# Streaming encoder step on 8 cores: another order of the first loads and projections, decode keys and values in full f32 by column groups

**Profiler page.** The page is one execution under the profiler, slowest core; times in us unless marked ns, Lnnn a source line. Parts: engine busy times, 40 slices in busy tenths (PEclk is TensorE's granted clock), DMA queues, the critical chain, the costliest instruction groups (busy, mean ns, idle before and its releaser), DMA issues.

```text
span 601.0 us, 10018 instructions; the slowest of 8 cores (596.7 to 601.0 us)
## 1 busy us (share of the span) xinstructions
PE 576.3 (96%) x3923; PEld 520.4 (87%) x3923; DVE 362.7 (60%) x725; ACT 278.4 (46%) x535; POOL 119.6 (20%) x119
## 2 busy tenths in 40 slices
PE   2989999999999999999999999999999999999994
PEld 1987878878787878789879899999999999999994
DVE  3885736575767476625344448599878554355464
ACT  4975423333352444312265457466544344353663
POOL 0504230505040404000003315313222010010013
PEclk9999799999999999999999999999999999999998
DMA  8864602020202020201206506276666666656501
GB/s 212 255 212 121 178 0 71 1 71 2 72 1 71 1 71 0 73 1 58 109 1 212 175 1 235 90 272 179 190 187 180 179 189 183 185 177 186 168 2 71
DMA packets 26206, 69.77 MB, mean 116 GB/s; under 512 B 2752, under 2 KB 11624, under 8 KB 25264
## 3 DMA queue, kind: packets, MB, share of 16 engines
q1 hardware_dynamic: 26160, 69.14, 37.6%
HBM read 67.37 MB, written 1.86 MB: 115 GB/s over the span
## 4 chain that ended last, share of the span: by engine, by line
PE 87%; DVE 4%; DMA 4%; ACT 2%; POOL 1%; issue 1%; SPq 0%; DVEq 0%; POOLq 0%; ACTq 0%
PE bank L100 24%; PE bank L102 24%; PE bank L101 24%; PE state_sums L995 3%; DMA group_raw<-w_group 2%; PE bank L1055 1%; DMA slab_raw<-slabs 1%; PE bank L933 1%; PE bank L934 1%; POOL x_sq L641 1%; DVE group_lo L1210 1%; DMA x_raw<-x_pre 1%; PE bank L1066 1%; PE bank L900 1%; PE bank L970 1%
## 5 line engine op out<-in xcount | busy, mean ns | idle before, releaser
L1428 DVE TENSOR_TENSOR slab_lo<-slab_raw,slab_hi 128x1024 fp32r<-128x1024 f32 x76 | 105.0, 1396 | 19.4 <-ACT slab_hi L840 19.4
L100 PE MATMUL bank<-kv_hi,x_hi 128*128 128x512 f32 x272 | 111.7, 411 | 0.0
L102 PE MATMUL bank<-kv_hi,x_lo 128*128 128x512 f32 x272 | 108.0, 397 | 0.0
L101 PE MATMUL bank<-kv_lo,x_hi 128*128 128x512 f32 x272 | 107.9, 397 | 0.0
L840 ACT ACTIVATE slab_hi<-slab_raw 128x1024 fp32r<-128x1024 f32 x82 | 85.3, 1053 | 40.0 <-DMA slab_raw<-slabs 39.7
L100 PE MATMUL bank<-h_hi,slab_hi 128*128 128x260 f32 x320 | 90.6, 283 | 0.2 <-DVE h_lo L1445 0.2
L102 PE MATMUL bank<-h_hi,slab_lo 128*128 128x260 f32 x320 | 90.3, 282 | 0.0
L101 PE MATMUL bank<-h_lo,slab_hi 128*128 128x260 f32 x320 | 90.2, 282 | 0.0
L641 POOL TENSOR_TENSOR x_sq<-x_sq 128x512 f32<-128x512 f32 (+3 forms) x32 | 50.2, 1569 | 175.5 <-ACT x_sq L694 156.2
L102 PE MATMUL bank<-u_hi,slab_lo 128*128 128x260 f32 x256 | 72.3, 283 | 0.0
L100 PE MATMUL bank<-u_hi,slab_hi 128*128 128x260 f32 x256 | 72.3, 282 | 0.0
(11 more groups left out here) (323 smaller groups left out, 1093.9 us busy)
## 6 DMA issues: line engine op xcount, KB each, us to landing
slab_raw<-slabs SPq DMA_DIRECT2D x82, 512.0 KB, 4.9
x_raw<-x_pre SPq DMA_DIRECT2D x14, 512.0 KB, 5.6
group_raw<-w_group SPq DMA_DIRECT2D x6, 1024.0 KB, 8.5
kv_raw<-w_kv SPq DMA_DIRECT2D x8, 512.0 KB, 11.2
x_raw_main<-x_main SPq DMA_DIRECT2D x2, 520.0 KB, 7.7
x_raw<-x_main SPq DMA_DIRECT2D x2, 520.0 KB, 4.9
x_now<-x_main SPq DMA_DIRECT2D x1, 1040.0 KB, 9.8
y<-x_now SPq DMA_DIRECT2D x4, 260.0 KB, 2.3
```

The lines of the kernel that those rows point to most:

```text
L100: pe.matmul(out, w_hi, x_hi, start=first, stop=False)
L101: pe.matmul(out, w_hi, x_lo, start=False, stop=False)
L102: return pe.matmul(out, w_lo, x_hi, start=False, stop=last)
L1428: dve.tensor_tensor(slab_lo[n % RING][:], slab_raw[n % RING][:], slab_hi[n % RING][:], ALU.subtract).then_inc(slab_lo_made, 1)
```

**Timings so far.**

- median of 3 runs: 602.59 us (602.38 to 603.98)
- profiled execution: 603.46 us, span 601.0 us on the slowest core
- busy share PE / DVE / ACT / POOL: 96% / 60% / 46% / 20%
- mean granted TensorE clock of the cores: 0.991 to 0.996
- PE's waits on the slowest core: for split weights: 13.5 us in 3, the longest 11.3
- for the sum of squares on POOL; for nothing shown: 2.2 us in 2; 1.2 us in 1
- PE busy, of the last 11 us (590 to 601): 3.45 us

**Task.**

```
h = rmsnorm(x, g_mix); q_m, k_m, v_m, o_m, i, f, q_a, k_a, v_a = split(h @ w_in)
h_m = sigmoid(o_m) * rmsnorm(mlstm(q_m, k_m, v_m, i, f))   # 4 heads of 128, state carried over the tokens
o_a = window attention(q_a, k_a, v_a)                      # 8 query / 2 key heads, window 128, sinks, ALiBi
x += concat(h_m, o_a) @ w_out
x += square(relu(rmsnorm(x, g_mlp) @ w_up)) @ w_down
x += sigmoid(rmsnorm(x, g_ple) @ w_ple_gate) * (p @ w_ple_proj)
y = rmsnorm(x, g_final)
```

**Patch.** The first prefix block and the mLSTM key/value weights are loaded first, in chunks, and multiplied as they arrive (kv0), for both of the block's tiles at once in four banks. The decode keys and values are no longer split products: the decode tokens (x_dec, gains multiplied in) are the stationary operand of f32 matmuls against the unsplit weights, one group of 32 array columns for each quarter of the result (kv_dec), two chunks ahead of kv0. The chain of gate rows of the first block is cut into three parts (rowsA, rowsB, rowsC) with splits between them. Eleven f32 products of constants come first (warm). The own and the decode tokens come after the first block, and GpSimd makes their low parts. Attention's 14 steps are spread anew: six prefix blocks instead of seven have them beside their tiles.

```diff
+START_WARM = 11
...
-X_MAIN, X_SIDE, X_PRE0, X_AGAIN = 0, 1, 2, 2 + NPRE
-SET_DEC, SET_OWN = 0, SETS - 1
-T_DEC, T_OWN = 0, 1 + 2 * NPRE
+X_PRE0, X_MAIN, X_SIDE, X_AGAIN = 0, 1, 2, 2 + NPRE
+SET_PRE0, SET_DEC, SET_OWN = 0, 1, SETS - 1
+T_DEC, T_OWN = 2, 1 + 2 * NPRE
 N_T = T_OWN + 2
 GROUP_KVA, GROUP_QA, GROUP_QM, GROUP_OM = 0, 1, 3, 5
-JOBS = [("kva", 0), ("kva", 1), ("group", GROUP_QA), ("gate", 0), ("kv", 0), ("kv", 1), ("group", GROUP_QA + 1)]
-JOBS += [("kv", c) for c in range(2, KC)] + [("group", g) for g in range(GROUP_QM, GROUP_OM + 2)]
+JOBS = [("kv", c) for c in range(4)] + [("gate", 0)] + [("kv", c) for c in range(4, KC - 1)]
+JOBS += [("kva", 0), ("kv", KC - 1), ("kva", 1)] + [("group", g) for g in range(GROUP_QA, GROUP_OM + 2)]
...
-    return (t + 1) // 2
+    return SET_PRE0 if t < T_DEC else SET_DEC if t == T_DEC else (t + 1) // 2
 def x_of_set(s):
-    return s + 1
+    return {SET_PRE0: X_PRE0, SET_DEC: X_SIDE}.get(s, s + 1)
+def slot_of(i):
+    return i % 2 if i <= X_SIDE else (i - X_SIDE - 1) % 2
+def load_of(i):
+    return 1 if i <= X_SIDE else 1 + sum(slot_of(k) == slot_of(i) for k in range(X_SIDE + 1, i + 1))
 def first_of_set(t):
-    return t == T_DEC or t % 2 == 1
+    return t in (0, T_DEC) or t > T_DEC and t % 2 == 1
 def last_of_set(t):
-    return t % 2 == 0
+    return t in (1, T_DEC) or t > T_DEC and t % 2 == 0
+def kv_count(t):
+    return t + 1 if t < T_DEC else t
...
-    plan = [("x0", X_MAIN)] + split("kva", 0) + [("x1", X_MAIN)] + split("kva", 1) + [("sq", X_MAIN), ("kva", 0), ("kva", 1)] + tokens(X_SIDE)
-    plan += split("group", GROUP_QA) + [("ms", X_MAIN), ("kva", 2)] + split("gate", 0) + split("kv", 0, 1) + [("kva", 3), ("ms", X_SIDE)]
-    plan += [("gates", SET_DEC), ("rs_cols", 0)] + [("kva_out", n) for n in range(4)]
-    plan += [("rows", SET_DEC), ("qs", 0)] + split("group", GROUP_QA + 1) + [("qs", 1)] + split("kv", 2) + [("qs", 2)] + split("kv", 3, 4)
-    plan += [("qs", 3)] + split("kv", 5, 6, 7) + tokens(X_PRE0)
-    plan += [("kv", T_DEC), ("cols", SET_DEC), ("kw", T_DEC), ("vt", T_DEC), ("gates", 1), ("ms", X_PRE0), ("rows", 1)]
-    plan += [("kT", 0), ("upd", T_DEC), ("C", SET_DEC)]
-    for b in range(NPRE):
+    plan = [("warm", 0), ("x0", X_PRE0), ("kv_dec", 0)] + split("kv", 0) + [("kv_dec", 1), ("kv0", 0)] + split("kv", 1) + [("x1", X_PRE0)]
+    plan += [("kv_dec", 2), ("kv0", 1)] + split("kv", 2) + [("sq", X_PRE0), ("kv_dec", 3), ("kv0", 2)] + split("kv", 3) + split("gate", 0)
+    plan += [("kv_dec", 4), ("kv0", 3)] + split("kv", 4, 5) + tokens(X_MAIN) + [("kv_dec", 5), ("gates", SET_PRE0), ("ms", X_PRE0)]
+    plan += [("kv_dec", 6), ("kv0", 4)] + split("kv", 6) + split("kva", 0) + [("rowsA", SET_PRE0), ("sq", X_MAIN), ("kv_dec", 7), ("kv0", 5)]
+    plan += split("kv", 7) + [("rowsB", SET_PRE0), ("kv0", 6), ("dec_out", 0)] + split("kva", 1) + [("rowsC", SET_PRE0), ("kv0", 7), ("kva", 0)]
+    plan += [("cols", SET_PRE0)] + tokens(X_SIDE) + [("vt", 0), ("kw", 0), ("vt", 1), ("kw", 1), ("kva", 1)] + split("group", GROUP_QA)
+    plan += [("ms", X_MAIN), ("rs_cols", 0), ("kva_out", 0), ("kva_out", 1), ("kva", 2), ("kva", 3), ("gates", SET_DEC), ("ms", X_SIDE)]
+    plan += [("rows", SET_DEC), ("upd", 0), ("upd", 1), ("C", SET_PRE0), ("qs", 0), ("rs_cols", 1), ("kva_out", 2), ("kva_out", 3), ("qs", 1)]
+    plan += split("group", GROUP_QA + 1) + [("cols", SET_DEC), ("qs", 2), ("kw", T_DEC), ("vt", T_DEC)] + tokens(X_SIDE + 1) + [("qs", 3), ("kT", 0)]
+    plan += [("att", 0), ("upd", T_DEC), ("C", SET_DEC), ("gates", 2), ("ms", X_SIDE + 1), ("rows", 2)]
+    t = 3
+    plan += [("v", t), ("k", t), ("cols", 2), ("vt", t), ("kw", t)] + tokens(4) + [("att", 1)]
+    for b in range(1, NPRE):
         t, s = 2 * b + 1, b + 1
-        if b == 0:
-            plan += [("v", t)] + tokens(s + 2) + [("k", t), ("cols", s), ("vt", t), ("kw", t), ("att", 0)]
-        else:
-            plan += [("v", t), ("cols", s), ("upd", t - 1), ("C", s - 1), ("vt", t)] + tokens(s + 2) + [("k", t), ("kw", t), ("att", 2 * b)]
-        plan += [("gates", s + 1), ("v", t + 1)] if b == 0 else [("v", t + 1), ("gates", s + 1)]
-        plan += [("vt", t + 1), ("upd", t)]
+        if b > 1:
+            plan += [("v", t), ("cols", s), ("upd", t - 1), ("C", s - 1), ("vt", t)] + tokens(s + 2) + [("k", t), ("kw", t), ("att", 2 * b - 1)]
+        plan += [("v", t + 1), ("gates", s + 1), ("vt", t + 1), ("upd", t)]
         if b < NPRE - 1:
             plan += [("ms", s + 2)]
-        plan += [("rows", s + 1), ("k", t + 1), ("kw", t + 1), ("att", 2 * b + 1)]
+        plan += [("rows", s + 1), ("k", t + 1), ("kw", t + 1), ("att", 2 * b)]
         if b in (2, 4):
             plan += split("group", GROUP_QM + b // 4)
-    plan += [("qs", 4), ("bc_split", 0)] + [("qs", n) for n in range(5, 8)]
+    plan += [("att", UNITS + 1), ("qs", 4), ("bc_split", 0)] + [("qs", n) for n in range(5, 8)]
...
+    kva_bank = [acc_bank[0][:, 0:2 * P], acc_bank[0][:, 2 * P:4 * P], k_bank[:, 0:2 * P], k_bank[:, 2 * P:4 * P]]
+    def dec_quarter(q):
+        return acc_bank[1][q * DEC:(q + 1) * DEC, 0:2 * DK]
+    def k_of(t):
+        return work[0] if t == 1 else k_bank
+    def v_bank_of(t):
+        return work[1] if t == 1 else v_bank
     num_bank, den_bank = [gate_bank, acc_bank[0], work[0], gate_bank], [small_bank, acc_bank[1], work[1], small_bank]
-    qs_bank = [acc_bank[0], acc_bank[1], work[0], work[1]] + [work[0], work[1]] * 2 + [work[0], v_bank, work[0], work[1]]
+    qs_bank = [v_bank, work[0], work[1], v_bank] + [work[0], work[1]] * 2 + [work[0], v_bank, work[0], work[1]]
...
         sp.dma_start(gains[:], a["gains"]).then_inc(gains_in, 16)
+        sp.dma_start(x_dec[:], a["x_side"][:, :, 0:DEC]).then_inc(x_dec_in, 16)
+        load_x(X_PRE0, (0,))
+        load_kv(0)
+        load_kv(1)
+        load_x(X_PRE0, (1,))
+        load_kv(2)
+        sp.dma_start(wg_raw[:], a["w_gate"]).then_inc(wg_in, 16)
+        for dst, src in ( (gate_bias, "gate_bias"), (consts, "consts"), (sel, "sel")):
+            sp.dma_start(dst[:], a[src]).then_inc(const_in, 16)
+        load_masks(SET_PRE0)
+        load_kv(3, 4, 5, 6, 7)
+        load_x(X_MAIN)
         for half in (0, 1):
             part = slice(half * KC // 2, (half + 1) * KC // 2)
-            sp.dma_start(x_raw_main[:, part, :], a["x_main"][:, part, :]).then_inc(x_in[0][half], 16)
             sp.dma_start(group_raw[0][:, part, :], a["w_group"][GROUP_KVA][:, part, :]).then_inc(kva_in[half], 16)
-        for dst, src in ( (gate_bias, "gate_bias"), (consts, "consts"), (sel, "sel")):
-            sp.dma_start(dst[:], a[src]).then_inc(const_in, 16)
+        load_group(GROUP_QA)
+        for dst, src in ((C_dec[:], a["state"]), (m_dec[:], a["state_m"]), (pick[:], a["pick_dec"]), (causal_dec[:], a["causal_dec"]),
+                         (g_head[:], a["g_head"]), (sink_in[:].rearrange("p g j -> p (g j)"), a["sinks"].partition_broadcast(P))):
+            sp.dma_start(dst, src).then_inc(late_in, 16)
         load_x(X_SIDE)
-        load_group(GROUP_QA)
-        sp.dma_start(wg_raw[:], a["w_gate"]).then_inc(wg_in, 16)
         load_masks(SET_DEC)
-        for dst, src in ((C_dec[:], a["state"]), (m_dec[:], a["state_m"]), (pick[:], a["pick_dec"]), (causal_dec[:], a["causal_dec"]),
-                         (negdist[:], a["negdist"]), (negdist_dec[:], a["negdist_dec"]), (kT_dec[:, 0:WINDOW], a["cache_kT"]),
-                         (cache_v[:], a["cache_v"]), (g_head[:], a["g_head"]),
-                         (sink_in[:].rearrange("p g j -> p (g j)"), a["sinks"].partition_broadcast(P))):
-            sp.dma_start(dst, src).then_inc(late_in, 16)
-        for c in range(KC):
-            if c == 4:
-                sp.wait_ge(kva_ps, 4)
-                load_group(GROUP_QA + 1)
-            sp.dma_start(kv_raw[:, c, :], a["w_kv"][c]).then_inc(kv_in[c], 16)
-        load_masks(1)
-        load_x(X_PRE0)
-        load_x(X_PRE0 + 1)
+        sp.wait_ge(kva_ps, 4)
+        load_group(GROUP_QA + 1)
+        load_x(X_SIDE + 1)
+        sp.wait_ge(x_lo_made, 2 * X_SIDE + 2)
+        sp.wait_ge(ms_done, X_SIDE + 1)
+        for dst, src in ((negdist[:], a["negdist"]), (negdist_dec[:], a["negdist_dec"]), (kT_dec[:, 0:WINDOW], a["cache_kT"]), (cache_v[:], a["cache_v"])):
+            sp.dma_start(dst, src).then_inc(att_in, 16)
+        load_masks(2)
+        load_x(X_SIDE + 2)
         load_group(GROUP_QM)
         load_group(GROUP_QM + 1)
...
-            if step == "x1" and n not in (X_MAIN, X_AGAIN) or step == "sq":
+            if step in ("x0", "x1") and n in (X_MAIN, X_SIDE):
+                w, half = x_width(n), int(step == "x1")
+                part = slice(half * KC // 2, (half + 1) * KC // 2)
+                pool.wait_ge(x_lo_made, 2 * n + half)
+                pool.wait_ge(x_hi_made, 2 * n + half + 1)
+                pool.tensor_tensor(x_lo[slot_of(n)][:, part, 0:w], raw_of(n)[:, part, 0:w], x_hi[slot_of(n)][:, part, 0:w], ALU.subtract).then_inc(x_lo_made, 1)
```

(202 more changed lines are left out.)

137 lines of the change are left out of this document (65 added, 72 removed).

**Estimate beforehand.** The prediction took the matmul engine (TensorE), busy 96% of the span, as the bound. Its terms, +2 - 6 - 4.5 - 2 - 2 + 1, summed to -11.5 us: 591 us predicted, range 584 to 598.

**Effect.** Run time went up by 3.1%.

The changed kernel takes 621.97 us, the one before 602.49 us beside it: a ratio of 1.0307, 95% interval 1.0288 to 1.0327. It is 19.5 us slower. In some executions of any kernel, the old one too, one or both dies run at a lower clock for a reason of their own; all times given here leave such executions out.

What follows compares the result with a forecast made beforehand.

Steps and rivals of the forecast that it cites:

- TensorE bounds the kernel: Whole changed stretch to the last products: matmul engine busy 96% of the span, so the first 80 us reach the end.
- Decode keys and values as f32 column groups: Decode keys and values: 48 matmuls of 11.1 us become 32 in full f32, 4 to 8 us less.
- the estimate of 3.4 us: Time of the 32 f32 decode matmuls if four column groups run side by side; 13.8 us one after another.
- The start 2 us later: Kernel start: the first operand is now the third half-megabyte, not the second, so real work starts 2 us later.
- Constant products: Kernel start: eleven constant products fill the wait, so first real ones run at the high level, 4 to 5 us less.
- Smaller waits: First projections: eight chunks of twelve matmuls, 2.8 us each, hide one chunk's split; 2 us of smaller waits go.
- The dip of the clock: Between 60 and 70 us, granted clock 0.60 and 0.72 loses 3.4 us; 2 us counted as gained, though it may stay.
- New waits where attention has one slot less: Where attention loses a slot and its last step stands directly before the projections: 1 us more.
- The way to slower that was named: Column groups one after another (+2.7 us) and first eight chunks starved by some 10 us: 607 us; slower given 0.05.

**Why the prediction was wrong.**

The forecast was 591 us, 11.5 us faster; measured were 621.97 us, 19.5 us slower. The main cause: once the first prefix block has been multiplied, no large product is left to run beside the chains of VectorE, ScalarE and GpSimd that the small steps need, and TensorE stands still, then multiplies at half rate for a while. Between 36 us and the update of the second block's first tile it is idle 19.2 us, before 4.1 us. Further on, a wait of 2.5 us inside attention's last steps and the half rate behind it cost 5.4 us. Moving three groups of steps in the list took 622.0 to 612.67 us, and cutting GpSimd's sums of squares on top of that took it to 607.9 us.

- "TensorE bounds the kernel, so what is won or lost in the first 80 us reaches the end": right for the losses too. The lead of the kernel before is 20.2 us at the last prefix update and 19.3 us at the end of the two traces.
- Decode keys and values as f32 column groups, 4 to 8 us less: right by the traces, though no run has this part alone. Eight chunks at 0.57 us are 4.6 us where 48 split products took 11.1 us, 6.5 us less; the estimate of 3.4 us had taken the four groups as fully side by side. The Trainium skill, page "TensorEngine Tiling (Array Packing)", section "When to Use Tiling", gives four tiles for a stationary operand of 32 columns; the trace agrees that four run together, with four products of 256 columns in 0.57 us where one f32 product of that width takes 0.43 us.
- The start 2 us later: about right in kind. The first f32 product starts at 12.2 us (11.3 before), the first split product at 14.8 us, and up to 36 us the time without useful products is 13.1 us against 12.7.
- Constant products, 4 to 5 us less: wrong, nothing. Added alone to the kernel before they left it at 602.49 us against 602.26. Less was to be had than forecast: only 36 of the 48 first products of the kernel before were at the low rate (until 20.0 us), some 3 us by estimate at 0.21 us instead of 0.12. And the constant products end 3.4 us before the first real product there, 3.2 us in the changed kernel. In the kernel before with constant products the high rate lasts for four real products and is gone at 12.3 us; in the changed kernel the first 512-column products are 0.43 us apart up to 16.7 us, and 0.23 from 17.0 us. That is the step from 1.2 to 2.4 GHz. The Trainium skill, page "TensorE: Matmul & The Clock Gate", section "What's actually happening", calls the low rate the default that activity lifts; the trace agrees as far as idle time ahead of slow products goes.
- Smaller waits, 2 us less: this is the step that failed. The forecast looked only at the eight chunks and took for granted that everything behind them would be covered as before. Up to 36 us that holds (0.9 us of waits from 12.2 us on), but the eighth chunk itself already waited 4.2 us for its split, which stood behind the first gate rows and the squares of the own tokens. In the old list the decode product of 11 us covered the token split of the first prefix block, and the product of that block's first tile (62.9 to 76.4 us) its gate rows. The new list spends both early. The waits other than those of the start went from 6.0 to 21.9 us.
- The dip of the clock, 2 us less: wrong in sign. There are more dips since there are more waits; the mean granted clock fell from 0.991 to 0.970 on the slowest cores. By estimate it was 0.984 before and not 0.991, as that column shows 1.00 for the first 8.7 us of products, which were spaced at half rate.
- New waits where attention has one slot less, 1 us more: right place, wrong size. The stretch grew by 6.7 us. Of these 1.3 us are an attention step that the old list had ahead of it; 5.4 us are the wait of 2.5 us and some 25 products behind it at half rate. Walking the attention step ahead of the gate rows, and nothing else, brought 616.3 us.
- The way to slower that was named, starved chunks and column groups one after another, did not happen: TensorE waited 3.9 us for these loads in all, 3.2 of them at the first, and the column groups ran side by side.

What the order can give was overrated in turn after the result. With splits put ahead of the gate rows the kernel fell by about 2 us where 7 were expected, since the chain of gate rows then took over as the wait. Part of that chain's length is GpSimd, and the move brought it about: three of its operations now ran beside GpSimd's sums of squares and took 4.35 us instead of 1.56. VectorE's 4x256 sum of two operands takes 1.35 us beside these sums and 0.41 us without. The Trainium skill, page "SBUF — State Buffer", section "SBUF: two separate sides", says that a VectorE operation with two SBUF inputs and a GpSimd operation that reads SBUF lock each other out of a shared port; the trace agrees.

Open: the last 5.6 us, from 607.9 to 602.3 us, were not taken apart by a run. By the trace that kernel still waits 4.6 us for the own tokens' root of the mean square, 3.1 us before the gates of the second block and 1.4 us for the split of a weight group. Nor do the runs separate how much of the 4.8 us, from 612.67 to 607.9, is slowed VectorE and how much the earlier mean squares. And no run has the new start or the f32 decode products alone; what is said of them is read from the traces.

**What to carry to other kernels.**

When a large product is moved to the front to fill the start, ask what it covered where it stood: list each chain of the vector engines that ran beside it and name the product that will cover it now. A gap of TensorE can cost more than its length, as the products behind it run at half rate (2.5 us of waiting cost 5.4 us); and a short gap between filler products and the real ones can undo the filler. A wait that is moved is not removed: check by what grows in the list of waits, and by whether a moved chain now falls on GpSimd's work. When two traces are compared at a mark, check that both lists have done the same work by then.

**What the runs showed of the hardware.**

- A VectorE operation on only 4 partitions is slowed by GpSimd's work on other buffers by as many microseconds as a wide one: 0.41 to 1.35 us for 4x256, and 1.27 us with GpSimd's sums cut to 2.25 us beside them for a 128x1024 subtraction. A scalar multiplication of 4x4 took 1.57 us instead of 0.21 in the changed kernel, while GpSimd made low parts.
- Eleven f32 products of constants over 7 us bought nothing with 3.4 us of idle time behind them (602.49 against 602.26 us).
- Half rate does not follow every wait of the changed kernel: behind 2.0 us at 52.7 us and 1.2 us at 56.4 us the granted clock stays at 1.00 (54 to 62 us), behind 2.1 us at 61.8 us it is 0.50 from 66 to 68 us.
- In the trace of the kernel before, the clock column says 1.00 for the first products although their spacing of 0.21 us for 256 columns is that of 1.2 GHz; with constant products ahead of them the column says 0.61 for 11.3 to 20 us. The spacing is the surer sign.
